# Mamba-2 sample outputs from the carried state: masked C columns times the turned state, turned back by a selector matmul

## What was changed

The sample term of a step was eight products, one a batch: the turned state of the batch as weights (128x128), its four C columns as moving data, four columns of output each, channels on the partitions. Now the masked C columns are the weights: `cm` holds for each batch 32 columns, of which only its own four aren't zero. The turned state is the moving data, 128 columns. Batches b and b+4 accumulate into the same 32 partitions of bank 5, in the column group 32*(b%4) of the array, so that the outputs stand with tokens on the partitions. VectorE copies this block of 128x128 to `ysT` (`ssd_gather`). One slab later a product with the selector `sel` (four 32x32 identities under each other) sums the four parts and turns the result back to channels on the partitions (`ssd_c`), into the place where it was before. VectorE's `ssd_b` moves from before the next `k_split` to after it, directly ahead of `ssd_update`. The sample products now stand ahead of the prompt's product with the carried chunk state.

```diff
--- before.py
+++ after.py
@@ -122,6 +122,7 @@
         gsel = sb("gsel", [P, 2])
         gneg = sb("gneg", [P, 2])
         segmask = sb("segmask", [NH, T])
+        sel = sb("sel", [P, NS])
         prm = sb("prm", [P, 120 + 104 + 124])
         lev = ExitStack()
         mlo = alloc(lev, "mlo", [P, KT, NM], F32R)
@@ -248,6 +249,8 @@
         s0 = alloc(lev, "s0", [P, 2, NB, NST])
         s0T = alloc(lev, "s0T", [P, NB, P])
         bm = alloc(lev, "bm", [2 * NS, 4, NST])
+        cm = alloc(lev, "cm", [P, NB, NS])
+        ysT = alloc(lev, "ysT", [P, P])
         lev.close()
         mixers.close()
 
@@ -1056,7 +1059,7 @@
                         pe.wait_ge(*at("st_out", 1))
                     mm(B[2 + h][:, 0:T], head_bcast(2 * j + h), R_CS).then_inc(S("abc"), 1)
                 if j > 0:
-                    pe.wait_ge(*at("yo_read", j))
+                    pe.wait_ge(*at("yo_read", 2 * j))
                 else:
                     pe.wait_ge(*at("tok_read", 3))
                 for h in range(2):
@@ -1091,12 +1094,14 @@
                                 .then_inc(S("y_mm"), 1)
                 pe.wait_ge(*at("eb_ready", j + 1))
                 pe.wait_ge(*at("s0_T", 2 * j + 2))
+                pe.wait_ge(*at("masked", 2 * g + 1))
+                for b in range(NB):
+                    r = NS * (b % 4)
+                    q = pe.matmul(B[5][r:r + NS, 320:320 + P], lhsT=cm[:, b, :], rhs=s0T[:, b, :],
+                                  start=b < 4, stop=b >= 4, tile_position=(0, r))
+                q.then_inc(S("yo_mm"), 1)
                 mm(B[4][:, 256:256 + P], pvT[:, j * P:(j + 1) * P], xc[:, 10 + g, P:NP])
-                for b in range(NB):
-                    q = mm(B[4][:, 384 + NL * b:384 + NL * (b + 1)], s0T[:, b, :],
-                           xc[:, 10 + g, NP + NL * b:NP + NL * (b + 1)])
-                q.then_inc(S("yo_mm"), 1)
-                pe.wait_ge(*at("masked_b", g + 1))
+                pe.wait_ge(*at("masked", 2 * g + 2))
                 for r in range(2):
                     rows = slice(NS * r, NS * (r + 1))
                     q = pe.matmul(B[6 + r][:, :],
@@ -1104,6 +1109,11 @@
                                   rhs=bm[rows, :, :].rearrange("p b n -> p (b n)"),
                                   start=True, stop=True, tile_position=(NS * r, 0))
                 q.then_inc(S("upd_mm"), 1)
+
+            def ssd_c(j):
+
+                pe.wait_ge(*at("yo_read", 2 * j + 1))
+                mm(B[4][:, 384:384 + NS], ysT[:, :], sel[:, :]).then_inc(S("yo_mm"), 1)
 
             def gate_sums():
 
@@ -1137,6 +1147,9 @@
                 j = ssd_at(y, SSD_AT + SSD_HALF)
                 if j is not None:
                     ssd_b(j)
+                j = ssd_at(y, SSD_AT + SSD_HALF + 1)
+                if j is not None:
+                    ssd_c(j)
                 if y == GATE_AT:
                     gate_sums()
             for g in range(8):
@@ -1670,7 +1683,7 @@
             def ssd_states(j):
                 sc_.wait_ge(*at("ebc", j + 1))
                 if j > 0:
-                    sc_.wait_ge(*at("yo_read", j))
+                    sc_.wait_ge(*at("yo_read", 2 * j))
                     sc_.wait_ge(*at("s0_decayed", j))
                 a(eb[:, :], B[4][:, 0:P + NS], ACT.Exp).then_inc(S("eb_ready"), 1)
                 if j == 0:
@@ -1678,7 +1691,7 @@
                 for i in range(2):
                     sc_.wait_ge(*at("s0_t_mm", 2 * j + i + 1))
                     if j > 0:
-                        sc_.wait_ge(*at("yo_mm", j))
+                        sc_.wait_ge(*at("yo_mm", 2 * j - 1))
                     a(s0T[:, 4 * i:4 * i + 4, :], v3(B[6 + i][:, :], P), ACT.Copy).then_inc(S("s0_T"), 1)
 
             def ssd_b(j):
@@ -2383,7 +2396,13 @@
             def masked_b(g):
 
                 tt(bm[:, :, :], btok[0:2 * NS, 2, g, :].unsqueeze(1).to_broadcast([2 * NS, 4, NST]),
-                   bsel[:, :].unsqueeze(2).to_broadcast([2 * NS, 4, NST]), ALU.mult).then_inc(S("masked_b"), 1)
+                   bsel[:, :].unsqueeze(2).to_broadcast([2 * NS, 4, NST]), ALU.mult).then_inc(S("masked"), 1)
+
+            def masked_c(g):
+
+                flat = cm[:, :, :].rearrange("p b t -> p (b t)")[:, 0:NL]
+                own = bass.AP(tensor=flat.tensor, offset=flat.offset, ap=[flat.ap[0], [NS + NL, NB], [1, NL]])
+                v.tensor_copy(own, vsplit(xc[:, 10 + g, NP:T], NB)).then_inc(S("masked"), 1)
 
             def c_b():
                 v.wait_ge(*at("cb_mm", 1))
@@ -2394,6 +2413,10 @@
             def sample_tokens():
                 v.wait_ge(*at("btok", 3))
                 v.wait_ge(*at("bsel", 2))
+                for r in range(4):
+                    me.step(v.tensor_copy(sel[NS * r:NS * (r + 1), :], ident[NS * r:NS * (r + 1), NS * r:NS * (r + 1)]))
+                me.link(v.memset(cm[:, :, :], 0.0))
+                masked_c(0)
                 masked_b(0)
                 tt(v3(xds[0:2 * NS, :], HP), v3(xdt[0:2 * NS, 2, :], HP), per_head(2, 2, 2 * NS), ALU.mult)                    .then_inc(S("xds"), 1)
 
@@ -2409,11 +2432,15 @@
                     stt(decs[:, h, :], B[2 + h][0:NS, NP:T], tokT[0:NS, 5, hd:hd + 1], negs[:, :],
                         ALU.subtract, ALU.add).then_inc(S("seg"), 1)
 
+            def ssd_gather(j):
+                v.wait_ge(*at("yo_mm", 2 * j + 1))
+                v.tensor_copy(ysT[:, :], B[5][:, 320:320 + P]).then_inc(S("yo_read"), 1)
+
             def ssd_b(j):
-                v.wait_ge(*at("yo_mm", j + 1))
+                v.wait_ge(*at("yo_mm", 2 * j + 2))
                 tt(yo[:, :], B[4][:, 256:256 + P + NS], eb[:, :], ALU.mult).then_inc(S("yo_read"), 1)
                 me.link(stt(hbuf[:, 0, :], xc[:, j, :], col(C_SSDD + j), B[5][:, 0:T], ALU.mult, ALU.add))
-                v.wait_ge(*at("yo_read", j + 1))
+                v.wait_ge(*at("yo_read", 2 * j + 2))
                 me.link(tt(hbuf[:, 0, P:T], hbuf[:, 0, P:T], yo[:, :], ALU.add))
                 tt(zs[:, j, :], zs[:, j, :], hbuf[:, 0, :], ALU.mult).then_inc(S("gated"), 1)
 
@@ -2424,6 +2451,7 @@
                     part = s0[:, j % 2, 4 * i:4 * i + 4, :]
                     tt(part, v3(B[6 + i][:, :], NST), part, ALU.add).then_inc(S("upd_read"), 1)
                 if j == 3:
+                    masked_c(1)
                     masked_b(1)
 
             def gate_root(g):
@@ -2457,9 +2485,10 @@
                     ssd_a(j)
                 j = ssd_at(y, SSD_AT + SSD_HALF)
                 if j is not None:
-                    ssd_b(j)
+                    ssd_gather(j)
                 j = ssd_at(y, SSD_AT + SSD_HALF + 1)
                 if j is not None:
+                    ssd_b(j)
                     ssd_update(j)
                 if y == GATE_AT:
                     for g in range(2):
```

## What the kernel has to compute

```python
# s0: state_ssd (8 batches, 16 heads, 64 head_dim, 128 d_state); 4 tokens a batch; 2 groups of 8 heads
y_off = jnp.einsum('bclgn,bcgrpn,bclgr->bclgrp', Cm, prev, jnp.exp(a_cs))
y = y_diag + y_off
...
y = y + d * xs
y = y.reshape(bt, L, D_C) * jax.nn.silu(z)
```

## Baseline

| | |
|---|---|
| time, median of 3 | 1915.94 us (1915.48 to 1919.81) |
| profiled execution, time / span | 1911.69 us / 1909.6 us |
| TensorE matmul busy | 1861.8 us, 97% |
| TensorE weight load busy | 1670.0 us, 87% |
| VectorE busy | 1087.9 us, 57% |
| ScalarE busy | 703.9 us, 37% |
| GpSimd busy | 238.1 us, 12% |
| chain of waits, share of TensorE | 85% |

### Its profile

One profiled execution on the slowest core, in us unless ns is written; L12 is line 12 of the kernel. 1 busy time (PEld: TensorE's weight loads), 2 busy tenths in 40 slices (PEclk: granted clock), 3 DMA queues, 4 the chain that ended last, 5 costly groups with the idle time before them and its releaser, 6 DMA issues.

```text
span 1909.6 us, 32156 instructions
## 1 busy us (share of the span) xinstructions
PE 1861.8 (97%) x12350; PEld 1670.0 (87%) x12350; DVE 1087.9 (57%) x1923; ACT 703.9 (37%) x1051; POOL 238.1 (12%) x259
## 2 busy tenths in 40 slices
PE   7999999999999999999999999999999999999998
PEld 4866677777776999986699999999999999999997
DVE  4795697764445656444245655555555555455554
ACT  2100143543333434334234444333444445444444
POOL 1013300001115131000022200000000000003200
PEclk9999999999999999999999999999999999999999
DMA  6332353356565658547745555555555555554453
GB/s 208 100 99 89 90 197 115 106 176 190 173 188 174 228 165 286 165 175 268 274 151 161 152 166 164 162 163 163 163 164 164 164 154 157 164 163 157 161 165 105
DMA packets 157954, 316.45 MB, mean 166 GB/s; under 512 B 16938, under 2 KB 39482, under 8 KB 152931
## 3 DMA queue, kind: packets, MB, share of 16 engines
q1 hardware_dynamic: 136146, 296.01, 49.6%
q10 hardware_dynamic: 21723, 19.27, 3.2%
HBM read 300.78 MB, written 14.89 MB: 165 GB/s over the span
## 4 chain that ended last, share of the span: by engine, by line
PE 85%; DVE 2%; DMA 2%; ACT 2%; POOL 1%; issue 1%; ACTq 0%; SPq 0%; DVEq 0%; POOLq 0%
PE bank L710 21%; PE bank L1147 19%; PE bank L1149 19%; PE bank L1148 19%; PE bank L1248 2%; PE bank L1260 1%; PE bank L764 1%; PE bank L779 1%; DMA out_s_ssd<-s 1%; PE bank L1270 1%; DMA xT<-x_spill 1%; DVE wlo L2483 1%; DMA kv<-in_cache_mem_v 0%; DVE raw_lo L2325 0%; PE bank L1102 0%
## 5 line engine op out<-in xcount | busy, mean ns | idle before, releaser
L1147 PE MATMUL bank<-hhi,whi 128*128 128x288 f32 x2128 | 632.5, 297 | 7.9 <-DVE wlo L2483 6.1
L1148 PE MATMUL bank<-hlo,whi 128*128 128x288 f32 x2128 | 629.0, 296 | 0.0
L1149 PE MATMUL bank<-hhi,wlo 128*128 128x288 f32 x2128 | 626.8, 295 | 0.0
L2483 DVE TENSOR_TENSOR wlo<-raw,whi 128x1024 fp32r<-128x1024 f32 (+1 forms) x270 | 330.7, 1226 | 382.2 <-ACT whi L1637 379.2
L1637 ACT ACTIVATE whi<-raw 128x1024 fp32r<-128x1024 f32 (+1 forms) x270 | 283.1, 1049 | 512.2 <-PE bank L1149 510.3
L1147 PEld LDWEIGHTS bank<-hhi,whi 128*128 128x128 f32 x2128 | 399.7, 188 | 9.6 <-DVE wlo L2483 7.0
L1149 PEld LDWEIGHTS bank<-hhi,wlo 128*128 128x128 f32 x2128 | 402.0, 189 | 0.0
L1148 PEld LDWEIGHTS bank<-hlo,whi 128*128 128x128 f32 x2128 | 400.6, 188 | 0.1
L710 PE MATMUL bank<-hT,raw 128*128 128x288 f32 x1024 | 262.7, 415 | 1.2 <-DVE hT L1975 1.2
L710 PEld LDWEIGHTS bank<-hT,raw 128*128 128x128 f32 x1024 | 195.4, 194 | 60.1 <-issue 7.4
L1147 PE MATMUL bank<-ahi,whi 128*128 128x288 f32 x688 | 204.1, 297 | 3.5 <-DVE alo L2723 1.6
(11 more groups left out here) (477 smaller groups left out, 2004.9 us busy)
## 6 DMA issues: line engine op xcount, KB each, us to landing
raw<-in_ffn_w_down SPq DMA_DIRECT2D x86, 512.0 KB, 3.8
raw<-in_ffn_w_gate SPq DMA_DIRECT2D x80, 512.0 KB, 3.6
raw<-in_ffn_w_up SPq DMA_DIRECT2D x80, 512.0 KB, 3.6
raw<-in_w_in SPq DMA_DIRECT2D x64, 512.0 KB, 3.6
raw<-in_xa_wk SPq DMA_DIRECT2D x32, 512.0 KB, 3.9
raw<-in_xa_wv SPq DMA_DIRECT2D x32, 512.0 KB, 4.6
raw<-in_w_out SPq DMA_DIRECT2D x32, 512.0 KB, 3.9
raw<-in_xa_wq SPq DMA_DIRECT2D x32, 512.0 KB, 3.9
```

Of the source, the lines that this page charges most:

```text
L1147: pe.matmul(out, lhsT=wh[:, wo:wo + P], rhs=xh, start=first, stop=False)
L1148: pe.matmul(out, lhsT=wh[:, wo:wo + P], rhs=xl, start=False, stop=False)
L1149: return pe.matmul(out, lhsT=wl[:, wo:wo + P], rhs=xh, start=False, stop=last)
L2483: tt(wlo[:, s % 2, wsl], raw[:, s % 4, wsl], whi[:, s % 2, wsl].bitcast(F32), ALU.subtract)\
```

## Measured

Change in run time: -0.29%.

| | before | after |
|---|---|---|
| time, median of 20 | 1917.74 us (1911.34 to 1928.22) | 1912.95 us (1909.58 to 1916.68) |
| ratio | | 0.9971, 95% interval 0.9958 to 0.9984 |
| profiled execution, time / span | 1911.69 us / 1909.6 us | 1914.09 us / 1912.1 us |
| TensorE matmul busy | 1861.8 us | 1857.8 us |
| VectorE busy | 1087.9 us | 1089.0 us |

The change makes the kernel 0.3% faster, 4.8 us by the medians; 4.9 us slower was forecast. The measured time lies inside the forecast range of 1911 to 1929 us, on the other side of the kernel before.

A forecast was written before the change was run, and what follows sets the result against it. TensorE was taken to set the end, its matmuls 85% of the chain of waits. Products -7.3, selector +2.4, waits +9.3 and setup +0.5 gave +4.9 us, about 1921 us, range 1911 to 1929.

The forecast's parts named there:

- The clock, put at nothing in the sum: TensorE's granted clock: no term in the main sum; only the opposing case counted 1.8 us for it.
- The sum of +4.9 us: Whole kernel: -7.3 products, +2.4 selector product, +9.3 TensorE waits, +0.5 setup, so slower, about 1921 us.
- the rival: Split waits on ScalarE anyway, TensorE's row decides, 0.79 clock after first step goes: -7.3 + 2.4 - 1.8, 1909 us; faster 0.17.
- The price of the products with four column groups: TensorE, each SSD step: 16 masked products at 0.96 us replace 1.88 us, saving 0.92 a step, 7.3 in all.
- The selector product: TensorE, each SSD step: this product and its change of kind cost about 0.3 us, 2.4 in all.
- The waits of TensorE for VectorE: Tail, update, next split in a row, 4.0 us plus 0.1 signalling against a 2.8 us slab: 9.3 us of waits.
- The 0.5 us for setting up the selector and the mask: VectorE: setting up the selector and the mask may cost 0.5 us.

## Looking back

### Why the prediction was wrong

**The main cause of the measured gain is the clock of TensorE.** The kernel has the same time at full clock before and after, 1892.5 us (23 executions) and 1892.8 (20), and loses 23.3 us to half clock, the lower level of TensorE's granted clock, before and 18.1 us after: 5.2 us, with a standard error of about 1, and so the whole gain. The 128x4 products bring the half clock on. Added to the changed kernel they raised the lost time from 18.1 to 30.6 us; the same number of products with the same weights, one product of 0.32 us further ahead, but with 128 moving columns left it at 15.5 us; nearly taken out of the kernel before, they took 4.9 us of lost time with them.

**The clock, put at nothing in the sum: the step that failed.** The sum of +4.9 us had no term for the clock. Half clock stood only in the rival, as a single stretch of 1.8 us behind the first step; measured, the change took away 5.2 us of it. The profile of before had two such stretches in this stage, behind the first and the last step, and a second profile of the same kernel had five behind the eight steps. The page of the profile gave a warning: the profiled execution took 1911.69 us, under the lowest of the three times beside it (1915.48 us), and what varied between the executions was the clock. The forecast missed by 9.7 us, from +4.9 to -4.8. The clock is 5.2 us of this; the other 4.5 us are the terms below. With these put right and still no clock in it, the sum would have come to about zero; the gain is the clock's.

**The price of the products with four column groups: too high.** The forecast estimated 0.96 us for the 16 masked products from the ones with two groups (8 in 0.59 us), so a saving of 0.92 us a step. They took 0.58 us. The removed products it had put at 1.88 us, from the start of their weight loads to the start of the next product; on the matmul's row they took 1.78. The saving is 1.2 us a step, 9.6 us in all, of which the prompt's product behind them gave back 0.1 us a step: 8.8 us where 7.3 were forecast. A masked product takes 0.036 us an instruction, where an instruction of 128 columns over the full width took 0.117 (16 in 1.88 us), 3.2 times as much. The Trainium skill, TensorE: Matmul & The Clock Gate, Part 3 on packing small matmuls, has 2.38 times for three column tiles of 512 columns; the ratio here is for four groups, at 128 columns.

**The selector product: too high.** 0.3 us a step were forecast, 2.4 in all; it took 0.14, 1.1 in all.

**The waits of TensorE for VectorE: right in place, and nearly in size.** VectorE's tail (decay, sums and gate) had been moved one slab later, straight in front of the state update and the split of the next slab. The forecast was a wait of 1.4 us in the five steps without a turn of the keys, 0.6 in the two with one, 1.3 in the step with the second mask, which it added up to 9.3 us (these terms give 9.5). Two slabs behind the selector take 7.16 us where they took 5.69 (1.47 more, of them 1.15 shown as a wait on the split's low part) in four steps; in the last it is 1.6 us (against the second profile of before, since half clock lies over that step in the first), with a turn of the keys 0.6, with the second mask 1.3: 10.0 us in all. The chain of waits shows why: tail 1.5 us, update 1.3, split 1.2, against a slab of 2.8. With the selector product done at once these waits were gone and the steps 1.15 us shorter. The 0.5 us for setting up the selector and the mask were not seen on TensorE: it reached the stage at 417.50 us before and at 417.31 after.

**Waits that went away elsewhere: not seen.** Before the change TensorE waited 0.7 us in steps 2 and 6 for a split that ScalarE had started late, since it waited 4.5 and 4.2 us for the store of an earlier state. After it ScalarE waited 2.1 and 1.9 us and TensorE not at all, and these steps came out 1.0 us shorter for it. Taken together, in us: -9.6 for the products, +0.8 for the one behind them, +1.1 for the selector, +10.0 for the slabs behind it, -1.9 for the waits that went: +0.4 at full clock, and 0.3 by the executions. The prediction had +4.9.

**What the clock follows.** The Trainium skill, TensorE: Matmul & The Clock Gate, Part 1, has two levels, 1.2 and 2.4 GHz, and puts the lower one down to an engine that has been idle. The levels agree with the traces (a slab product every 0.43 or 0.23 us). The reason differs from what is measured here: behind the 128x4 products TensorE shows 8.00 us busy of 8 in a window with the clock at 0.79, and the measurement decides. Waits of TensorE may bring half clock on as well, but not each time: the changed kernel's one stretch in the stage begins behind a wait of 2.02 us for a split, and the same wait stands in all seven traces, with half clock behind it in two. What of a 128x4 product the chip goes by, the runs don't tell.

### What to carry to other kernels

Compare the profiled execution's time and clock with the times beside it before reading a sum off one profile; with a spread of almost 1% the clock of each execution says more than a trace. Products with very few moving columns can cost twice: with full weights they take nearly as long as wide ones (1.78 us for 16 instructions, 1.88 with 128 columns), and half clock can follow, at 1.5 to 1.6 us a time. Swapping the operands so that the wide tile moves, in column groups, brought the first cost down to 0.58 us and took 5.2 us of half clock away. When a tail moves one slab later, ask which jobs of the same engine it now stands directly in front of: here it cost as much as the faster products had gained.

### What the hardware showed beyond that

- 16 instructions with 4 moving columns and 16 with 128 take nearly the same time over full weights, 1.78 and 1.88 us, but the same kernel lost 30.6 us to half clock with the first added and 15.5 us with the second.
- Four column groups in turn made 16 fp32 instructions of 128 columns take 0.58 us, 0.036 us each.
- The kernel's spread shrank with its time lost to half clock: 1911 to 1928 us before, 1910 to 1917 us after, in 20 executions each.
